# An eight-core transformer layer: the order of a tile's matmul groups, the engines of its statistics and the queue of its outputs

## What was changed

- The eight u groups stand ahead of Q, and gelu(u) is kept in a bf16 tile `uu`. The pieces of x1 and their bf16 copies (now steps of their own, `x1b`) are spread over v, k and u.
- In the middle of a tile vg comes first, then gg, then ga. The attention units (`qk`, `pv`) stand beside vg and gg, `sp` and `um` beside ga. The gates are finished as silu in `th` and multiplied into `am` at once, and `wout` alternates between the two halves of its input in all its groups.
- SyncE's loads of x, of x by tokens and of the table, and the store (`rst`) and reload (`rB`) of the row statistic, are steps of their own at other places of the list.
- The first tile's statistic comes from x by features: ScalarE squares it, TensorE sums with a matrix of ones, and the result stays on the chip. The first products wait for h in quarters.
- GpSimd, which makes the sums of the output, also begins its transfers, which SyncE did before.

```diff
@@ -80,21 +80,22 @@
 
     def x1_steps(t):
 
-        return {0: [("xres", t, 0), ("xres", t, 1), ("stat", t)], 2: [("rstat", t)],
-                3: [("x1", t, 0), ("xres", t, 2)], 5: [("x1", t, 1), ("xres", t, 3)],
-                7: [("x1", t, 2)], 9: [("x1", t, 3)]}
+        return {0: [("stat", t)], 1: [("rstat", t)], 3: [("x1", t, 0)], 4: [("x1", t, 1)],
+                5: [("x1b", t, 0), ("xsl", "xres", t, 2)], 6: [("x1b", t, 1), ("xsl", "xres", t, 3)],
+                7: [("x1", t, 2)], 8: [("x1b", t, 2)], 9: [("x1", t, 3)], 10: [("x1b", t, 3)]}
 
     def front(t):
         late = x1_steps(t - 1) if t > 0 else {}
         groups = [("v", t, 0), ("v", t, 1)] + ([("v", t, 2)] if t == 0 else [])
         groups += [("k", t, 0), ("k", t, 1)] + ([("k", t, 2)] if t == 0 else [])
+        groups += [("u", t, h) for h in range(8)]
         groups += [("q", t, h) for h in range(8)]
         yield weights(t, P_V)
         for i, g in enumerate(groups):
             if g == ("k", t, 0):
                 yield weights(t, P_K)
-            if g[0] == "q" and g[2] % 2 == 0:
-                yield weights(t, P_Q + g[2] // 2)
+            if g[0] in ("u", "q") and g[2] % 2 == 0:
+                yield weights(t, (P_U if g[0] == "u" else P_Q) + g[2] // 2)
             yield g
             yield from late.get(i, [])
...
@@ -109,39 +110,44 @@
     def middle(t):
         nxt = t + 1 < NT
         yield ("p", t)
-        for j in range(16):
-            name = "ga" if j < 8 else "gg"
-            if j % 2 == 0:
-                yield weights(t, (P_GA if j < 8 else P_GG) + (j % 8) // 2)
-            yield (name, t, j % 8)
-            if j % 2 == 0:
-                yield ("qk", t, j // 2)
-            if j >= 3 and j % 2 == 1:
-                yield ("pv", t, (j - 3) // 2)
-            if nxt and j in (1, 4, 7, 10):
-                yield ("xst", t + 1, (j - 1) // 3)
-            if nxt and j == 11:
+        for i in range(24):
+            j = i % 8
+            if i in (0, 4):
+                yield weights(t, P_VG + 2 * (i // 4))
+                yield weights(t, P_VG + 2 * (i // 4) + 1)
+            if i >= 8 and i % 2 == 0:
+                yield weights(t, (P_GG if i < 16 else P_GA) + j // 2)
+            if i < 8:
+                yield ("vg", t, i // 4, i % 4)
+            else:
+                yield ("gg" if i < 16 else "ga", t, j)
+            if i >= 16:
+                yield ("sp", t, j)
+                yield ("um", t, j)
+            if i % 2 == 0 and i < 16:
+                yield ("qk", t, i // 2)
+            if i % 2 == 1 and 3 <= i <= 17:
+                yield ("pv", t, (i - 3) // 2)
+            if i == 8:
+                yield ("vgn", t)
+            if nxt and i == 2:
+                yield ("tab", t + 1)
+                yield ("xsl", "h", t + 1, 0)
+            if nxt and i == 3:
+                yield ("xsl", "h", t + 1, 1)
+                yield ("xtm", t + 1, 0)
+            if not nxt and i in (2, 3):
+                yield ("xsl", "xres", t, i - 2)
+            if nxt and i in (7, 10, 13, 16):
+                yield ("xst", t + 1, (i - 7) // 3)
+            if nxt and i in (8, 11, 14):
+                yield ("xtm", t + 1, (i - 5) // 3)
+            if nxt and i == 17:
                 yield ("xr", t + 1)
-        for half in range(2):
-            yield weights(t, P_VG + 2 * half)
-            yield weights(t, P_VG + 2 * half + 1)
-            for b in range(4):
-                yield ("vg", t, half, b)
-                if half == 0 and b == 1:
-                    yield ("pv", t, 7)
-        yield ("vgn", t)
-        for h in range(8):
-            if h % 2 == 0:
-                yield weights(t, P_U + h // 2)
-            if h >= 2:
-                yield ("sp", t, h - 2)
-            yield ("u", t, h)
-            if h >= 2:
-                yield ("um", t, h - 2)
-        yield ("sp", t, 6)
-        yield ("sp", t, 7)
-        yield ("um", t, 6)
-        yield ("um", t, 7)
+            if nxt and i == 18:
+                yield ("rst", t + 1)
+            if nxt and i == 22:
+                yield ("rB", t + 1)
...
@@ -151,19 +157,25 @@
             yield ("wout", t, f)
             if nxt and f == 0:
                 yield ("carry", t + 1)
-            if nxt and f in (1, 4, 7, 10):
-                yield ("h", t + 1, (f - 1) // 3)
+            if nxt and f in (1, 3, 5, 7):
+                yield ("h", t + 1, (f - 1) // 2)
+            if nxt and f in (2, 4):
+                yield ("xsl", "h", t + 1, f // 2 + 1)
+            if nxt and f in (6, 8):
+                yield ("xsl", "xres", t, f // 2 - 3)
 
     yield ("setup",)
-    yield ("xst", 0, 4)
-    for j in range(4):
-        yield ("xst", 0, j)
-    yield ("xr", 0)
-    yield ("h0",)
+    for c in range(4):
+        yield ("x0", c)
+    yield ("x0", 4)
+    yield ("r0",)
     for c in range(4):
         yield ("h", 0, c)
+    yield ("h0",)
     for t in range(NT):
         yield from front(t)
+        if t == 0:
+            yield ("bias",)
         if t > 0:
             yield from last(t - 1)
         yield from middle(t)
...
+                    if kind == "x0":
+                        c = step[1]
+                        pe.wait_ge(*at("onesf"))
+                        if c < 4:
+                            if c == 0:
+                                k, f = take("x0")
+                            for i in range(4 * c, 4 * c + 4):
+                                pe.wait_ge(*at("sq0", i))
+                                pe.matmul(psum[k][:, :], lhsT=onesf[:, :], rhs=sq[:, i % 2, :], start=(i == 0),
+                                          stop=(i == 15)).then_inc(*sig("mm", "x0", i))
+                        else:
+                            k, f = take("x0f")
+                            pe.wait_ge(*at("sq0", 16))
+                            for i in range(16):
+                                ins = pe.matmul(psum[k][:, 0:128], lhsT=onesf[:, :], rhs=xtm[:, i * 128:(i + 1) * 128], start=(i == 0),
+                                                stop=(i == 15))
+                            ins.then_inc(*sig("mm", "x0", 16))
...
-                        pe.wait_ge(*at("h", t, 3))
+                        if pair == 2:
+                            pe.wait_ge(*at("h0"))
                         blocks = (1 + 2 * pair, 2 + 2 * pair) if pair < 2 else (0,)
                         for i, b in enumerate(blocks):
                             for kc in range(16):
+                                if pair == 0 and i == 0 and kc % 4 == 0:
+                                    pe.wait_ge(*at("h", t, kc // 4))
                                 ins = pe.matmul(psum[k][:, i * 256:i * 256 + 256], lhsT=hT[:, kc, b * 128:(b + 1) * 128],
                                                 rhs=wslot(n)[:, kc, :], start=(kc == 0), stop=(kc == 15))
...
@@ -467,14 +494,15 @@
                         for e in f:
                             pe.wait_ge(*e)
                         pe.wait_ge(*at(*ready(n)))
-                        if c == 0:
-                            pe.wait_ge(*at("att", t, 7))
                         c0 = (c % 2) * 128
-                        for kc in range(16):
-                            if c == 0 and kc >= 8:
+                        for i in range(16):
+                            kc = i // 2 + 8 * (i % 2)
+                            if c == 0 and kc < 8:
+                                pe.wait_ge(*at("ga", t, kc))
+                            elif c == 0:
                                 pe.wait_ge(*at("um", t, kc - 8))
                             ins = pe.matmul(psum[k][:, :], lhsT=wslot(n)[:, kc, c0:c0 + 128], rhs=am[:, kc, :],
-                                            start=(kc == 0), stop=(kc == 15))
+                                            start=(i == 0), stop=(i == 15))
...
@@ -511,20 +539,41 @@
             def _(act):
                 for step in STEPS:
                     kind = step[0]
-                    if kind == "setup":
+                    if kind == "x0":
+                        c = step[1]
+                        if c < 4:
+                            act.wait_ge(*at("xin%d" % c))
+                            for i in range(4 * c, 4 * c + 4):
+                                if i >= 2:
+                                    act.wait_ge(*at("mm", "x0", i - 2))
+                                act.activation(out=sq[:, i % 2, :], in_=ys[:, i, :], func=AF.Square).then_inc(*sig("sq0", i))
+                        else:
+                            act.wait_ge(*at("xs0", 0))
+                            act.activation(out=xtm[:, :], in_=xs[:, 0, :], func=AF.Square).then_inc(*sig("sq0", 16))
+                    elif kind == "r0":
+                        act.wait_ge(*at("eps"))
+                        act.wait_ge(*at("mm", "x0", 15))
+                        act.activation(out=rB[:, 0:512], in_=psum[of("x0")][:, :], func=AF.Sqrt, scale=1.0 / D,
```

(171 more changed lines are left out.)

60 lines of the change are left out of this document (14 added, 46 removed).

## What the kernel has to compute

```python
def layer(x, p, pre_g, w_in, sink, ln_g, ln_b, ws, bs, w_out, post_g, w_pe, w_pg):
    h = rms_norm(x, pre_g)
    z = h @ w_in
    q, k, v, g_attn, u, vg, g_gmlp = jnp.split(z, IN_SPLITS, axis=-1)
    ...
    q = rope(q.reshape(B, S, N_HEADS, HEAD_DIM))
    k = rope(k.reshape(B, S, N_KV, HEAD_DIM))
    ...
    a = window_attention(q, k, v, sink) * jax.nn.silu(g_attn)
    m = spatial_gating(jax.nn.gelu(u, approximate=False), jax.nn.gelu(vg, approximate=False),
                       ln_g, ln_b, ws, bs) * jax.nn.silu(g_gmlp)
    y = jnp.concatenate([a, m], axis=-1) @ w_out
    x = x + rms_norm(y, post_g)
    x = x + jax.nn.sigmoid(x @ w_pg) * (p @ w_pe)
    return x
```

## Where the time went without the edit

| what | value |
|---|---|
| time, median of 3 runs | 5406.26 us (5403.44 to 5418.96) |
| profiled execution | 5385.99 us; span of its slowest core (core 2) 5384.4 us |
| spans of the other cores | 5335.7 to 5380.6 us |
| granted TensorE clock, mean | 0.952 on core 2 |
| TensorE busy | 4711.2 us (87%) |
| VectorE (DVE) busy | 2142.3 us (40%) |
| GpSimd (POOL) busy | 1641.1 us (30%) |
| ScalarE (ACT) busy | 1569.4 us (29%) |
| DMA moved | 973.19 MB, mean 181 GB/s |
| TensorE's wait of `sp` for the normalised vg (L780) | 25.4 us, 16 times, at most 1.8 |
| TensorE's wait of `wout` for its last inputs (L804) | 30.2 us, 16 times, at most 2.0 |
| reciprocal of a softmax denominator (L753) | 3353 ns each, 128 times |

### One profiled run, no edit

How to read it: one execution, slowest core, us unless ns; L and a number is a source line. 1 busy time by engine, 2 the same in 40 slices (tenths; PEclk the granted TensorE clock), 3 DMA queues, 4 the chain that set the end, 5 groups by cost and what they waited for, 6 DMA issues and landing times.

```text
span 5384.4 us, 67909 instructions; the slowest of 8 cores (5335.7 to 5384.4 us)
## 1 busy us (share of the span) xinstructions
PE 4711.2 (87%) x21777; PEld 2168.0 (40%) x22190; DVE 2142.3 (40%) x2140; ACT 1569.4 (29%) x2538; POOL 1641.1 (30%) x1233
## 2 busy tenths in 40 slices
PE   1898789889899888999888889888998888899897
PEld 0343344344444344444444434344443444444343
DVE  1423444335343453444335343353443435442352
ACT  0322232223323323333223322323323223322222
POOL 0325143141422414233141422414233141421412
PEclk9999899999999999999999999999999999999998
DMA  7899888765654645545564564645556455554533
GB/s 162 166 202 209 182 216 231 205 214 158 189 183 172 214 154 182 173 180 195 175 179 158 189 187 164 206 151 187 169 180 210 164 175 165 187 175 180 189 133 118
DMA packets 146724, 973.19 MB, mean 181 GB/s; under 512 B 24144, under 2 KB 24144, under 8 KB 30544
## 3 DMA queue, kind: packets, MB, share of 16 engines
q1 hardware_dynamic: 132992, 884.66, 49.4%
q0 software_dynamic: 13392, 84.15, 9.9%
HBM read 945.91 MB, written 106.99 MB: 196 GB/s over the span
## 4 chain that ended last, share of the span: by engine, by line
PE 62%; DMA 15%; DVE 8%; POOL 5%; issue 5%; ACT 4%; DVEq 0%; SPq 0%; POOLq 0%; ACTq 0%
PE ps L497 15%; PE ps L476 15%; PE ps L406 15%; PE ps L418 9%; DMA r_s<-sb_stt 4%; DMA sb_wr<-w_s 4%; DMA sb_xtm<-xtok 3%; POOL sb_sA L872 3%; PE ps L377 2%; PE ps L506 2%; DVE sb_ys L717 2%; POOL sb_qT L883 2%; DVE sb_ys L713 2%; DMA sb_wr<-w_all 2%; DMA w_s<-sb_wr 1%
## 5 line engine op out<-in xcount | busy, mean ns | idle before, releaser
L406 PE MATMUL ps<-sb_hT,sb_wr 128*128 128x512 bf16 x7986 | 1816.1, 380 | 11.9 <-DMA sb_wr<-w_all 1.0
L497 PE MATMUL ps<-sb_am,sb_wr 128*128 128x512 bf16 x4016 | 983.9, 397 | 242.4 <-ACT sb_am L560 201.8
L406 PEld LDWEIGHTS ps<-sb_hT,sb_wr 128*128 128x128 bf16 x8192 | 798.0, 98 | 950.3 <-issue 12.1
L476 PE MATMUL ps<-sb_am,sb_wr 128*128 128x512 bf16 x4016 | 887.7, 379 | 37.1 <-DVE sb_am L804 30.2
L497 PEld LDWEIGHTS ps<-sb_am,sb_wr 128*128 128x128 bf16 x4096 | 410.6, 101 | 779.1 <-issue 347.0
L418 PE MATMUL ps<-sb_wr,sb_hT 128*128 128x512 bf16 x2048 | 481.9, 399 | 168.6 <-DMA sb_wr<-w_s 157.2
L912 POOL TENSOR_TENSOR sb_acc<-sb_acc,sb_sq 128x512 f32<-128x512 f32 x240 | 319.5, 1331 | 984.4 <-ACT sb_sq L635 984.3
L476 PEld LDWEIGHTS ps<-sb_am,sb_wr 128*128 128x128 bf16 x4096 | 399.1, 98 | 518.6 <-issue 46.3
L917 POOL TENSOR_TENSOR sb_ys<-sb_ys,sb_spA 128x512 f32<-128x512 f32 x256 | 324.2, 1267 | 616.7 <-DVE sb_spA L726 616.6
L726 DVE TENSOR_TENSOR sb_spA<-ps,sb_th 128x512 f32<-128x512 f32 x256 | 177.1, 692 | 811.2 <-ACT sb_th L569 807.0
L702 DVE TENSOR_TENSOR sb_sB<-ps,sb_tab 128x512 f32<-128x512 f32 x160 | 109.8, 686 | 891.7 <-ACT sb_sA L546 891.7
(11 more groups left out here) (89 smaller groups left out, 3569.7 us busy)
## 6 DMA issues: line engine op xcount, KB each, us to landing
sb_wr<-w_s SPq DMA_DIRECT2D x533, 1024.0 KB, 7.3
sb_wr<-w_all POOLq DMA_DIRECT2D x75, 1024.0 KB, 14.0
sb_xtm<-xtok SPq DMA_DIRECT2D x65, 1024.0 KB, 7.4
sb_xs<-xwin SPq DMA_DIRECT2D x64, 1024.0 KB, 6.9
sb_xs<-xres SPq DMA_DIRECT2D x64, 1024.0 KB, 7.8
yout<-sb_ys SPq DMA_DIRECT2D x64, 1024.0 KB, 6.0
w_s<-sb_wr SPq DMA_DIRECT2D x38, 1024.0 KB, 14.4
sb_tab<-tab SPq DMA_DIRECT2D x16, 640.0 KB, 10.0
```

What stands on the lines that cost most here:

```text
L406: ins = pe.matmul(psum[k][:, :], lhsT=wslot(n)[:, kc, c0:c0 + 128], rhs=hT[:, kc, 0:512], start=(kc == 0), stop=(kc == 15))
L476: ins = pe.matmul(psum[k][:, :], lhsT=wslot(n)[:, kc, c0:c0 + 128], rhs=am[:, kc, :], start=(kc == 0), stop=(kc == 15))
L497: ins = pe.matmul(psum[k][:, :], lhsT=wslot(n)[:, kc, c0:c0 + 128], rhs=am[:, kc, :], start=(kc == 0), stop=(kc == 15))
```

## Forecast, written ahead of the run

The prediction took TensorE, busy for 87% of the span, to bound the kernel. From 5406 us it took 511 us of gains and added 55 us of allowances, giving 4950 us, 8 times in 10 between 4870 and 5080.

## On the chip

Run time went down by 7.6%.

The changed kernel took 4984.0, 4985.4 and 5025.7 us, the kernel before 5403.4 to 5419.0: a ratio of 0.924, with a 95% interval of 0.9166 to 0.9314. The profiled execution took 4984.03 us, with a span of 4982.5 us on its slowest core, where the kernel before had 5384.4: 401.9 us less. This chip lets some executions of any program run at a lower clock on four of the eight cores; the comparisons leave those out.

What follows compares the result with a forecast made beforehand.

Steps and rivals of the forecast that it cites:

- The stop ahead of the gate product: TensorE waiting for ScalarE's bf16 copies of x1 before the gate product; removal to save 17.8 us in 15 tiles, 267 us.
- The reason given for the u groups: Between row statistic and gate product: 28 us of u matmuls, and x1 pieces get VectorE and GpSimd before rope begins.
- The stop at vg: TensorE waiting for weights at vg behind SyncE's 10.17 us statistic store; removal to save 11.5 us 14 times, 161 us.
- The new waits: Beside attention, added VectorE work and ScalarE changing between exp and gelu: 2.5 us per tile allowed, 40 us.
- The start and the first tiles: Before the first product, 62 us for 120.66, 58 less; 15 us allowed for GpSimd's outputs, busier DMA and first-pass weights.
- the old wait for the normalised vg: Wait for the normalised vg in the kernel before, 25 us in the earlier profile's table, claimed to go.
- The way to the other side: Late VectorE work holds PSUM banks through attention; TensorE stands 34 us per tile, 544 us, giving 5439 us; slower 0.02.

## Afterwards

### Why the prediction was right, and where two of its terms were not

The prediction was 4950 us, in a range of 4870 to 5080; the kernel took 4984.0, 4985.4 and 5025.7 us. The main cause was the one forecast: the kernel before stopped TensorE twice in nearly every tile (15 tiles ahead of the gate product, 14 at vg), and the change took both stops away. TensorE's busy time stayed at 4.7 ms (4711.2 and 4706.3 us), and a steady tile went from 324.1 to 296.9 us, 380 us over the 14 tiles measured.

**The stop ahead of the gate product.** Forecast: 17.8 us per tile, 267 us in all, because eight u groups now stand between the row statistic and the gate product. The wait fell from 201.8 to 21.2 us, all of it in the last tile. Its size was about right, but the prediction put it all down to the u groups. With u put back behind the gate product, and nothing else, the kernel took 5115.7 us, 120 to 130 us more than with u in front; with the x1 pieces and their bf16 copies put back to their old places as well it took 5206 to 5215, another 90 to 100, and a steady tile 313.7 us, 16.7 more than in the changed kernel. So the gain of some 225 us has two causes: time to hide the x1 pieces, and the new places of the pieces and their copies. Why the places matter is read from the chains and not isolated: ScalarE's copies for rope no longer stand behind a copy that waits for VectorE. With the old places 36.4 us of waits for weights ahead of the gate product came back as well, which the kernel before has too (25.5 us).

**The reason given for the u groups was half right.** The prediction also said that x1 would profit from having VectorE and GpSimd before rope begins. With u behind Q, so that x1 and rope share those engines again, the time was 4994.5 us, the same within the intervals, though GpSimd's rope products rose from 1266 to 2016 ns. By the Trainium skill, page SBUF — State Buffer, section "SBUF: two separate sides", VectorE operations with two SBUF inputs and GpSimd operations that read SBUF lock each other out for a whole instruction. The trace agrees: in the kernel before, a rope product on GpSimd took 1.28 us beside a VectorE product with one input in PSUM, and 3.33 us beside VectorE's x1 pieces, which have both in SBUF. No wait of TensorE came of it.

**The stop at vg.** Forecast: 11.5 us per tile, 161 us, since SyncE's queue held the weight loads behind a 10.17 us store of the row statistic. The mechanism was right. With that store and its reload moved, and nothing else, the kernel before went from about 5375 to 5195 us, and a steady tile from 324.1 to 311.2 us, 12.9 us. The term was a little small because it was taken from one window, whose stop was 9.8 us and cost 11.5; the mean stop was 157.2/14 = 11.2 us, and with the same 1.7 us on top it comes to 12.9. Ahead of the store SyncE had also stood 10.0 us for the statistic to be finished, which the prediction did not name.

**The new waits.** Forecast: 2.5 us per tile. This term missed. VectorE does the vg normalisation (four operations of 0.8 us, with a small chain of statistics ahead of them) before the softmax denominators of attention unit 3, so their PSUM bank comes free late and TensorE stands 4.6 us in each tile, 73.3 us in all. The clock falls with it: 10 us around one such stop ran at a granted clock of 0.66, and 30 us around another held 106 matmuls where 141 fit. By that window the estimate is 35 x 0.213 = 7.5 us per tile, or 120 us, not 40. With the normalisation moved behind unit 3 the stops became shorter and twice as many, and the 14 steady tiles took 4130.9 us in place of 4156.0 on the same core; the kernel's 4954.5 us is not told apart from 4985 by the times alone.

**The start and the first tiles.** Forecast: the first product 58 us earlier, with 15 us given back by the outputs, DMA and first-pass weights together. It came at 57 us, not at 121, but the second tile's sum of squares came only 21 us earlier (725 and 746 us on the slowest cores). So 43 us were given back, not 15: this term missed too. TensorE's waits for first-pass weights are 82 us where they were 26, and 94% of the sixteen DMA engines' time was busy from 100 to 200 us and 99% from 200 to 400 us, where the kernel before had 78 and 95%. That points to DMA; no run took a load away, so it isn't shown. The outputs seem to have a part in it: with SyncE starting them again the kernel took 4967 to 4972 us, the waits for first-pass weights were 51 us, and the second tile's sum of squares came at 701 us; this isn't isolated either. In the steady tiles they had no effect that can be seen (297.6 us against 296.9).

**Why the sum held all the same.** Errors went both ways. Per steady tile the vg stop gave 1.4 us more than forecast, the stop ahead of the gate product 1.1 us less, the new waits cost 5 us more. 12.9 + 16.7 + 1.7 (the old wait for the normalised vg) - 7.5 = 23.8 us of the 27.2 measured. The other 3 us weren't isolated; the wait ahead of `wout`, 14 us less in all, is one of them. With the 28 us more that the first tiles gave back, the forecast gain was 456 us and the measured one 402 between the profiled executions. The new waits (5 x 14) and the first tiles (28) missed by some 100 us together, and about half of that was covered by gains that the prediction had not counted, which is luck.

**The way to the other side** was TensorE held for PSUM banks by VectorE through all of attention, 34 us per tile and 5439 us. It is the mechanism of the new stop, at 7.5 us in place of 34: VectorE was busy for 9.0 of 10 us in the fullest windows beside attention, and its backlog cost one stop, not one per unit.

### What to carry to other kernels

In a queue that goes in order, look at what stands behind a wait: two waits of 10 us each on the queue that loads weights cost 180 us over 15 tiles, and moving them needed no new engine. Ask the same of a queue that is given new work. To hide a chain of work on other engines, put independent matmuls as long as the chain in front of its consumer, and keep waits for that chain out of the queues that feed the other chains. When long work has to go into an engine that is 90% busy, place it where the stops it makes stay short.

### What the runs showed of the hardware that was not expected

Stops of TensorE are not priced by their sum. On one core, 16 stops of about 4.6 us (73.4 us, longest 5.2) went with a mean granted clock of 0.974 and 4156.0 us for 14 steady tiles; 32 stops of about 2.2 us (70.1 us, longest 3.2) went with 0.981 and 4130.9 us. For the same number of matmuls TensorE was busy 24.7 us less over the whole span. Around the longer stop the granted clock read 0.66 over 10 us, between its two levels of 1.2 and 2.4 GHz; around a shorter one it read 1.00. By the Trainium skill, page TensorE: Matmul & The Clock Gate, section "Part 1: The HAM clock gate (the "warmup" mystery)", the array runs at 1.2 GHz after it has been idle and at 2.4 GHz under sustained work, and the rows around the longer stop agree with that; the shorter stop was followed by no fall.
